# One gather of 8 KB rows per pick becomes two gathers of 4 KB rows, with a semaphore each

## The chip, the cores and the metric

The kernel runs on all 8 cores of one Trainium2 chip. Each core computes 32 of the 256 output rows of its own and exchanges nothing with the others: every core has its own copy of the inputs. The metric is device time in microseconds (us), of the slowest core.

## The reference, cut to what matters

Two transformer-like layers over 256 tokens of width 1024. Each layer is a token mixer (attention), and behind it a "PEER" mixer, which is where the change is. For each token, 8 heads choose 16 of 16384 experts each; expert e has one row `u[e]` and one row `v[e]`, 1024 float32 numbers (4 KB) each.

```python
def peer_ffn(h, w_q, sub_keys, u, v):
    def block(xb):
        q = (xb @ w_q).reshape(PEER_BLOCK, PEER_HEADS, 2, PEER_HALF)
        s = jnp.einsum('phcd,hckd->phck', q, keys)
        sv, si = lax.top_k(s, PEER_TOPK)                       # per half of the key
        ...
        top_s, top_pos = lax.top_k(cand, PEER_TOPK)            # 16 of 256 pairs
        experts = jnp.take_along_axis(cand_idx, top_pos, axis=-1)
        g = jax.nn.softmax(top_s, axis=-1)
        act = jax.nn.gelu(jnp.einsum('phkd,pd->phk', u[experts], xb))
        return jnp.einsum('phk,phkd->pd', g * act, v[experts])
```

So u is wanted first, for a dot product with the token's row; the gate that comes out of it scales v, which is summed up.

## The kernel before, in words

**Tiles and picks.** Tokens lie on partitions. In layer 0 a core works on 128 tokens (its own 32 and those that its second layer looks at), one token a partition, and makes 128 picks: pick k is "expert number k of every token", k = 16 x head + rank. In layer 1 only the core's own 32 tokens are left. They stand on the 128 partitions four times over, each copy with a quarter of the picks, so there are 32 picks there. In both layers a pick is one indirect DMA that GpSimd (POOL) issues at L625: it reads 128 expert numbers, one a partition, from the column `idx[:, k]`, and brings 128 rows of 8 KB, 1 MB in all. The host has put u and v side by side, so that a row of the table `uv[l]` is u[e] followed by v[e].

**Slots.** The rows land in one of `SLOTS` = 7 places of 8 KB per partition in turn. `slot(i)` gives the two halves of the place of pick i, `slot(i)[0]` for u and `slot(i)[1]` for v. Each place has a semaphore `slot_full[s]`, raised when the whole gather has landed.

**One pick through the engines.** VectorE (DVE) waits for `slot_full` and multiplies u with the token's row and sums, in one instruction (L1161, `pick_dots`). ScalarE (ACT) turns that dot into a gate: gelu (L789), times the softmax weight (L790), and writes the gate on the diagonal of a 128x128 matrix (`diag`, L797). TensorE (PE) waits for `diag_ready` and multiplies that matrix with the v half, which adds gate x v to the sum in PSUM (`add_picks`: L1577 in layer 0, L1572 in layer 1). Its end raises `pick_used`. POOL waits for `pick_used` of the pick that had the slot seven picks earlier, and then issues the next gather into it.

**Exceptions at the ends.** The last pick of layer 0 doesn't go over PE: DVE multiplies v with the gate and adds the PSUM sum, in two halves (L1185). Ahead of the last picks PE runs a few idle transposes (`warm`, L1546).

**Routing.** The numbers in `idx` come from DVE: `routed` finds the top 16 of a head (some 8 us of small instructions, L1099 to L1143). DVE's program alternates: routing of head h+1, then the 16 dots of head h. Its queue is written by hand, as are those of the others; all run in program order.

**Weights.** The weights of the matrix products are loaded by SyncE (SP) into rings (L563), in layer 0 all before the picks but for a group that waits for `pick_used` of the pick before the last two (ahead of L563's second loop); they are blocks of 128 x 16 KB. At the very start of the kernel the first blocks come in quarters of 128 x 4 KB (L560), and the inputs x in rows of 4 KB.

## Time and profile before

| | us |
|---|---|
| median of 3 runs | 697.23 (696.71 to 697.60) |
| the profiled execution, its own time | 702.65 |
| its span on the slowest core (core 5) | 700.5 |
| spans of the 8 cores | 686.4 to 700.5 |
| 128 picks of layer 0, first gather issued to last dot started | 121.6 to 544.1 |
| 32 picks of layer 1, the same | 585.2 to 691.2 |

All times "at" some microsecond count from the span's start on core 5. The DMA share is the mean busy share of the core's 16 DMA engines; GB/s is what they moved. Idle time of an engine is named with what ended it ("released by").

### The profile page before, as it was taken

The page shows a single profiled execution, that of the slowest core. Times are in us where ns is not written, and L with a number is a line of the kernel's source. Part 1 is how long each engine was busy: PE and PEld are TensorE (multiplying, and loading weights), DVE is VectorE, ACT ScalarE, POOL GpSimd, SP SyncE. Part 2 cuts the span into 40 slices and gives each one's busy share as a digit, 9 for nine tenths or more (in the row PEclk, how much of TensorE's full clock was granted, in tenths as well). Part 3 has the DMA queues.
Part 4 walks back from the last instruction along what each step waited for, and adds up shares of the span by engine and source line. Part 5 has one row for each costly group of instructions (what it writes and reads, how often), then busy time and mean ns, then how long its engine had stood idle before and what let it go on. Part 6 is the DMA issues. An engine that isn't in the chain of part 4 may idle for free.

```text
span 700.5 us, 6154 instructions; the slowest of 8 cores (686.4 to 700.5 us)
## 1 busy us (share of the span) xinstructions
PE 476.3 (68%) x1879; PEld 238.9 (34%) x1879; DVE 367.4 (52%) x951; ACT 252.2 (36%) x706; POOL 172.7 (25%) x172
## 2 busy tenths in 40 slices
PE   7999999898567476486495386386565987423333
PEld 4787656873122132132132132132121643201001
DVE  3778324762654653744743743834333438747443
ACT  4697321134242242242333332432223342524222
POOL 1000000324323223233233142152320003252420
PEclk9999999999979979979989899899999998555555
DMA  8996999979999999999999999999998999999994
GB/s 238 327 315 223 302 310 276 292 222 313 330 310 320 334 320 333 332 326 331 332 327 338 328 309 333 332 330 322 327 335 300 302 335 332 330 335 334 342 322 143
DMA packets 28930, 217.93 MB, mean 311 GB/s; under 512 B 3297, under 2 KB 3809, under 8 KB 5729
## 3 DMA queue, kind: packets, MB, share of 16 engines
q0 software_dynamic: 23040, 167.78, 72.4%
q1 hardware_dynamic: 5762, 49.70, 22.6%
q8 instruction: 15, 0.25, 0.1%
q14 instruction: 17, 0.14, 0.1%
q10 hardware_dynamic: 96, 0.07, 0.0%
HBM read 217.40 MB, written 0.13 MB: 311 GB/s over the span
## 4 chain that ended last, share of the span: by engine, by line
DMA 41%; PE 32%; DVE 12%; issue 8%; ACT 6%; POOL 1%; ACTq 0%; DVEq 0%; POOLq 0%
DMA slots<-uv,route 40%; PE ps_lg L1577 10%; PE ps_mm L1497 4%; PE ps_mm L1385 2%; PE ps_mm L1321 1%; ACT L789 1%; PE ps_mm L1327 1%; PE ps_lg L1572 1%; PE ps_mm L1324 1%; ACT diag L797 1%; PE ps_mm L1508 1%; ACT gates L790 1%; DVE product L1161 1%; DVE route L1134 1%; DVE route L1137 1%
## 5 line engine op out<-in xcount | busy, mean ns | idle before, releaser
L1577 PE MATMUL ps_lg<-slots,diag 128*128 128x512 f32 x508 | 252.6, 637 | 138.9 <-ACT diag L797 137.5
L1161 DVE SCALAR_TENSOR_TENSOR product<-slots,h_rows 128x1024 bf16<-128x1024 f32 x160 | 194.1, 1225 | 241.9 <-DMA slots<-uv,route 241.9
L625 POOL DMA_INDIRECT slots<-uv,route x160 | 168.2, 1051 | 453.8 <-PE ps_lg L1577 270.0
L1577 PEld LDWEIGHTS ps_lg<-slots,diag 128*128 128x128 f32 x508 | 95.0, 200 | 295.2 <-ACT diag L797 206.3
L789 ACT ACTIVATE gates<-dots 128x1 f32<-128x1 f32 x160 | 32.0, 200 | 262.1 <-DVE product L1161 259.6
L1572 PE MATMUL ps_lg<-slots,diag 128*32 128x256 f32 x256 | 32.8, 626 | 61.8 <-ACT diag L797 61.8
L797 ACT ACTIVATE diag<-cf,gates 128x128 f32<-128x128 f32 (+1 forms) x159 | 61.2, 385 | 5.2
L790 ACT ACTIVATE gates<-gates,route 128x1 f32<-128x1 f32 x160 | 47.1, 294 | 5.2
L1572 PEld LDWEIGHTS ps_lg<-slots,diag 128*32 128x32 f32 x256 | 7.1, 141 | 86.6 <-ACT diag L797 86.4
L968 DVE TENSOR_TENSOR w_lo<-ring,w_hi 128x1024 fp32r<-128x1024 f32 x24 | 28.7, 1221 | 7.9 <-ACT w_hi L659 7.8
L659 ACT ACTIVATE w_hi<-ring 128x1024 fp32r<-128x1024 f32 x24 | 24.5, 1052 | 0.7 <-DMA ring<-w 0.7
L789 ACT ACT_TABLE_LOAD x10 | 12.8, 1283 | 31.8 <-DVE product L1161 31.8
L1321 PE MATMUL ps_mm<-w_hi,h_hi 128*128 128x512 f32 x48 | 20.4, 426 | 0.3 <-ACT w_hi L659 0.3
L1324 PE MATMUL ps_mm<-w_hi,h_lo 128*128 128x512 f32 x48 | 19.5, 406 | 0.0
L955 DVE TENSOR_TENSOR h_t<-ps_lg,cf 128x512 f32<-128x512 f32 x6 | 4.1, 692 | 23.6 <-PE ps_lg L1297 23.5
L1497 PEld LDWEIGHTS ps_mm<-h_t,ring_behind 128*128 128x128 f32 x128 | 15.6, 202 | 0.5 <-issue 0.5
L1497 PE MATMUL ps_mm<-h_t,ring_behind 128*128 128x128 f32 x128 | 15.8, 284 | 0.0
L1327 PE MATMUL ps_mm<-w_lo,h_hi 128*128 128x512 f32 x48 | 14.2, 402 | 0.4 <-DVE w_lo L968 0.4
L1385 PE MATMUL ps_mm<-ring,mix_t 128*128 128x512 f32 x32 | 14.1, 594 | 0.0
L1023 DVE TENSOR_REDUCE neg_max<-ps_lg 128x2 f32<-128x512 f32 x8 | 5.5, 690 | 14.8 <-PE ps_lg L1443 14.8
L1161 DVE DVE_READ_ACCUMULATOR product<-slots,h_rows 128x1 f32 x160 | 13.2, 82 | 0.0
L659 ACT ACTIVATE h_t<-ps_mm 128x256 f32<-128x256 f32 x8 | 3.1, 382 | 26.8 <-PE ps_mm L1497 21.6
(231 smaller groups left out, 516.0 us busy)
## 6 DMA issues: line engine op xcount, KB each, us to landing
ring<-w SPq DMA_DIRECT2D x13, 2048.0 KB, 11.6
ring_behind<-w SPq DMA_DIRECT2D x5, 2048.0 KB, 21.5
ring<-w SPq DMA_DIRECT2D x8, 512.0 KB, 13.4
slots<-uv,route POOLq DMA_INDIRECT x160
keys<-keys_t SPq DMA_DIRECT2D x2, 1024.0 KB, 14.5
slots<-w SPq DMA_DIRECT2D x1, 2048.0 KB, 12.9
h_t<-x_t SPq DMA_DIRECT2D x2, 512.0 KB, 7.8
xo<-x SPq DMA_DIRECT2D x1, 512.0 KB, 12.6
```

The lines of the kernel that those rows point to most:

```text
L625: pool.indirect_dma_start(out=slots[:, s * 2 * D:(s + 1) * 2 * D], out_offset=None, in_=uv[l], in_offset=bass.IndirectOffsetOnAxis(ap=idx[ ...
L659: return act.activation(dst, src, ACT.Copy, scale=scale)
L789: link(act.activation(gates[:, k:k + 1], dots[:, k:k + 1], ACT.Gelu_apprx_tanh))
L790: ins = act.activation(gates[:, k:k + 1], gates[:, k:k + 1], ACT.Copy, scale=weight[:, k:k + 1])
L797: act.activation(diag[:, i % DIAGS, 0:width], spread, ACT.Copy, scale=gates[:, k:k + 1]).then_inc(diag_ready, 1)
L968: dve.tensor_tensor(lo, raw, hi.bitcast(F32), ALU.subtract).then_inc(w_lo_ready, 1)
L1161: dve.scalar_tensor_tensor(out=product[:, k % 2, :], in0=slot(i)[0], scalar=1.0, in1=h_rows[:], op0=ALU.mult, op1=ALU.mult, accum_out=dots ...
L1321: pe.matmul(bank, rows_hi[:, c], hi[:, c], start=(c == 0 and not begun), stop=False)
L1385: ins = pe.matmul(begun["out", half], mix_t[:, c], w[:, c], start=False, stop=(c == C - 1))
L1497: ins = pe.matmul(bank[:, b * P:(b + 1) * P], w[:, c, at:at + P], h_t[:, 0, c, :], start=(c == 0), stop=(c == C - 1))
L1572: ins = pe.matmul(ps_lg[j * OWN:(j + 1) * OWN, 0, 0:PART], diag[:, i % DIAGS, 0:OWN], slot(i)[1][:, j * PART:(j + 1) * PART], start=(k == ...
L1577: ins = pe.matmul(ps_lg[:, half, :], diag[:, i % DIAGS, :], slot(i)[1][:, half * COLS:(half + 1) * COLS], start=(k == 0), stop=(k == last))
```

## The change

Every pick becomes two indirect DMAs of 128 rows of 4 KB. The host lays the tables one behind the other (u in rows 0 to 16383, v in rows 16384 to 32767), the first DMA fetches row e into the slot's first half, and the second, with the same index column and an offset of `EXPERTS * D` elements, row 16384 + e into the second half. Each half has a semaphore of its own, `u_in[s]` and `v_in[s]`. DVE waits for `u_in` ahead of the dot; PE waits for `v_in` as well as for `diag_ready`; DVE waits for `v_in` ahead of the last pick's sum. Nothing is added to POOL's waits: both DMAs stand behind the wait for the slot.

```diff
-        slot_full = [sem(f"slot_full{s}") for s in range(SLOTS)]
+        u_in = [sem(f"u_in{s}") for s in range(SLOTS)]
+        v_in = [sem(f"v_in{s}") for s in range(SLOTS)]
...
                         s = i % SLOTS
-                        pool.indirect_dma_start(out=slots[:, s * 2 * D:(s + 1) * 2 * D], out_offset=None, in_=uv[l],
-                                                in_offset=bass.IndirectOffsetOnAxis(ap=idx[:, k:k + 1], axis=0))\
-                            .then_inc(slot_full[s], 16)
+                        pool.indirect_dma_start(out=slot(i)[0], out_offset=None, in_=uv[l],
+                                                in_offset=bass.IndirectOffsetOnAxis(ap=idx[:, k:k + 1], axis=0)).then_inc(u_in[s], 16)
+                        pool.indirect_dma_start(out=slot(i)[1], out_offset=None, in_=uv[l],
+                                                in_offset=bass.IndirectOffsetOnAxis(ap=idx[:, k:k + 1], axis=0),
+                                                element_offset=EXPERTS * D).then_inc(v_in[s], 16)
...
-                    dve.wait_ge(slot_full[i % SLOTS], 16 * (i // SLOTS + 1))
+                    dve.wait_ge(u_in[i % SLOTS], 16 * (i // SLOTS + 1))
...
                 dve.wait_ge(last_gate, 1)
+                dve.wait_ge(v_in[LAST_PICK % SLOTS], 16 * (LAST_PICK // SLOTS + 1))
...
                     pe.wait_ge(diag_ready, used_events(i))
+                    pe.wait_ge(v_in[i % SLOTS], 16 * (i // SLOTS + 1))
...
-        "uv0": np.concatenate([a["peer_u"][0], a["peer_v"][0]], axis=1),
-        "uv1": np.concatenate([a["peer_u"][1], a["peer_v"][1]], axis=1),
+        "uv0": np.concatenate([a["peer_u"][0], a["peer_v"][0]], axis=0),
+        "uv1": np.concatenate([a["peer_u"][1], a["peer_v"][1]], axis=0),
```

POOL's queue at the first picks, before: the first seven gathers wait for their indices or for a weight block to be done with, the eighth for a used slot.

```order
L625 DMA slots<-uv,route 128x2048 [waits idx_ready] x2
L625 DMA slots<-uv,route 128x2048 x3
L625 DMA slots<-uv,route 128x2048 [waits mm_done] x2
L625 DMA slots<-uv,route 128x2048 [waits pick_used]
L625 DMA slots<-uv,route 128x2048 [waits pick_used,idx_ready]
```

The same queue after, the last three of those picks. L626 is the u gather and L628 the v gather.

```order
L626 DMA slots<-uv,route 128x1024 [waits mm_done]
L628 DMA slots<-uv,route 128x1024
L626 DMA slots<-uv,route 128x1024 [waits pick_used]
L628 DMA slots<-uv,route 128x1024
L626 DMA slots<-uv,route 128x1024 [waits pick_used,idx_ready]
L628 DMA slots<-uv,route 128x1024
```

The waits stand on the u gather alone; the v gather follows it, so POOL's queue has two DMAs where it had one, 320 in all.

PE's queue at the end of layer 1, before: the last two picks with the six idle transposes between them, then the final sum of squares.

```order
L1572 MATMUL ps_lg<-slots,diag 32x256 [waits diag_ready]
L1572 MATMUL ps_lg<-slots,diag 32x256 x3
L1546 MATMUL ps_pv<-cf 128x128 x6
L1572 MATMUL ps_lg<-slots,diag 32x256 [waits diag_ready]
L1572 MATMUL ps_lg<-slots,diag 32x256 x3
L1660 MATMUL ps_mm<-sums,fold 128x1 [waits sq_done,mm_out]
```

The same rows after.

```order
L1577 MATMUL ps_lg<-slots,diag 32x256 [waits v_in4,diag_ready]
L1577 MATMUL ps_lg<-slots,diag 32x256 x3
L1550 MATMUL ps_pv<-cf 128x128 x6
L1577 MATMUL ps_lg<-slots,diag 32x256 [waits v_in5,diag_ready]
L1577 MATMUL ps_lg<-slots,diag 32x256 x3
L1665 MATMUL ps_mm<-sums,fold 128x1 [waits sq_done,mm_out]
```

Nothing changed its place; the first matmul of each pick waits for one thing more.

## Rows read from the trace of the kernel before

**Rows 1.** The page: DMA busy share by slices, then the queue of the gathers.

```profile
DMA  8996999979999999999999999999998999999994
q0 software_dynamic: 23040, 167.78, 72.4%
```

**Rows 2.** The page: the chain that ended last, shares of the span by engine.

```profile
DMA 41%; PE 32%; DVE 12%; issue 8%; ACT 6%; POOL 1%; ACTq 0%; DVEq 0%; POOLq 0%
```

**Rows 3.** Waits, 162 to 540 us: who waited for whom, total us, times, longest.

```profile
POOL slots L625 <- PE ps_lg L1577: 249.3, 111, 11.5
DVE product L1161 <- DMA slots<-uv,route: 184.8, 96, 3.3
PE ps_lg L1577 <- ACT diag L797: 134.3, 76, 8.7
```

**Rows 4.** Timeline of DVE, layer 0's steady part: start, us, [idle before].

```profile
518.66 1.22 DVE L1161 SCALAR_TENSOR_TENSOR product<-slots,h_rows 128x1024 bf16<-128x1024 f32 x1 [1.92 <-DMA slots<-uv,route]
...
544.12 1.22 DVE L1161 SCALAR_TENSOR_TENSOR product<-slots,h_rows 128x1024 bf16<-128x1024 f32 x1 [2.07 <-DMA slots<-uv,route]
```

**Rows 5.** The chain in order of time: start, us, what.

```profile
205.20 8.75 DMA slots<-uv,route
...
526.17 17.92 DMA slots<-uv,route
```

**Rows 6.** Windows: span; busy PE, PEld, DVE, ACT, POOL; PE clock, DMA share, GB/s.

```profile
200.00:540.00 340.00, 220.18 (x441) 82.36 (x440) 168.79 (x389) 108.91 (x342) 106.26 (x105) 0.93 0.99 328
600.00:680.00 80.00, 29.64 (x230) 8.63 (x226) 46.25 (x117) 26.30 (x85) 29.17 (x24) 0.52 0.99 335
10.00:24.00 14.00, 13.75 (x50) 10.43 (x49) 9.36 (x19) 10.03 (x18) 0.00 (x0) 1.00 1.00 308
36.00:50.00 14.00, 14.00 (x69) 11.68 (x68) 11.47 (x18) 13.66 (x20) 0.00 (x0) 1.00 1.01 312
202.00:218.00 16.00, 14.97 (x33) 6.23 (x31) 6.34 (x11) 4.49 (x15) 7.57 (x8) 0.93 0.96 296
218.00:246.00 28.00, 14.12 (x29) 4.74 (x28) 15.84 (x50) 7.88 (x24) 7.54 (x8) 0.98 0.99 331
```

**Rows 7.** DMA packets of the windows 10 to 24 us and 36 to 50 us.

```profile
DMA packets 1292, 4.31 MB, mean 308 GB/s; under 512 B 142, under 2 KB 270, under 8 KB 1292
DMA packets 547, 4.37 MB, mean 312 GB/s; under 512 B 64, under 2 KB 64, under 8 KB 320
```

**Rows 8.** Timeline of the end of layer 0, one instruction a row.

```profile
545.38 0.20 ACT L789 ACTIVATE gates<-dots 128x1 f32<-128x1 f32 x1 [2.34 <-DVE product L1161]
545.62 0.29 ACT L790 ACTIVATE gates<-gates,route 128x1 f32<-128x1 f32 x1
545.95 1.41 DVE L1185 SCALAR_TENSOR_TENSOR xo<-slots,gates,ps_lg 128x512 f32<-128x512 f32 x2 [0.60 <-ACT gates L790]
```

**Rows 9.** Timeline of the end of layer 1: last two picks.

```profile
688.76 1.22 DVE L1161 SCALAR_TENSOR_TENSOR product<-slots,h_rows 128x1024 bf16<-128x1024 f32 x1 [1.24 <-DMA slots<-uv,route]
691.22 1.23 DVE L1161 SCALAR_TENSOR_TENSOR product<-slots,h_rows 128x1024 bf16<-128x1024 f32 x1 [1.23 <-DMA slots<-uv,route]
691.97 1.54 PE L1546 MATMUL ps_pv<-cf 128*128 128x128 f32 x6
693.45 1.08 PE L1572 MATMUL ps_lg<-slots,diag 128*32 128x256 f32 x8
```

**Rows 10.** Timeline of POOL: first and last of six stalls, then layer 1's start.

```profile
190.03 0.94 POOL L625 DMA_INDIRECT slots<-uv,route  x1 [2.01 <-PE ps_lg L1577]
202.46 0.94 POOL L625 DMA_INDIRECT slots<-uv,route  x1 [11.49 <-PE ps_lg L1577]
...
457.44 1.58 POOL L625 DMA_INDIRECT slots<-uv,route  x1 [11.14 <-PE ps_lg L1577]
...
586.42 0.94 POOL L625 DMA_INDIRECT slots<-uv,route  x1 [0.27 <-issue]
587.63 0.94 POOL L625 DMA_INDIRECT slots<-uv,route  x1 [0.27 <-issue]
```

**Rows 11.** POOL's gathers: all 160 (ns min/median/max), then by lines 162 to 540 us.

```profile
L625 POOL DMA_INDIRECT slots<-uv,route x160: 932/937/1980, 121.6 to 673.3; - x160
L625 POOL DMA_INDIRECT slots<-uv,route x117 | 120.4, 1029 | 251.5 <-PE ps_lg L1577 249.3 <-issue 2.1
```

**Rows 12.** The first transfer of the kernel, on an otherwise idle chain.

```profile
0.75 2.96 DMA cf<-consts
```

## Prediction

> **What bounds the kernel now.** I read the page first, then the chain of waits, then windows of the stage of the picks, and last the timelines of its two ends. The slices [rows 1] show the 16 DMA engines at nine tenths or more nearly everywhere, and the gathers' queue holds 167.78 MB, 160 gathers of 1 MB. The chain is DMA for 41% of the span [rows 2]. The waits of layer 0's picks form a ring: POOL waits 249.3 of 378 us for PE to free a slot, PE waits for ACT's diagonal, ACT for DVE's dot, and DVE 184.8 us for the gather [rows 3]. A ring in which everyone waits is either bound by its latency or by one member that is always busy. Here it is the second: the DMA share is 0.99 from 200 to 540 us and from 600 to 680 us, at 328 and 335 GB/s [rows 6], and one gather takes 17.92 us from issue to landing [rows 5], while picks come every (544.12 - 518.66) / 8 = 3.18 us [rows 4]. So 5.6 gathers stand in line at a time, and the line is the bound. The rule that follows for the change: something that only makes a pick's path shorter gives nothing while the line is full; it pays at the two places where the line ends, and where it runs thin. Something that makes a byte dearer pays or costs 160 times.
>
> **Part A, u before v at the ends of the layers: -2.8 us.** Of a pick's 3.18 us on the DMA engines, u takes the first half, 1.6 us. So the last dot of layer 0 starts 1.6 us earlier against v's landing. Today DVE's final sum starts 545.95 - 544.12 = 1.83 us after that dot's start, behind dot, gelu and gate [rows 4, 8]; with u early those 1.83 us shrink to 0.2 behind v. What is late next is nothing else: the sums of the earlier picks move by the same 1.6 us, as each is bound by its own dot and diagonal, and so do the last weight loads, that wait for a used pick. Gain 1.6. In layer 1 the last two gathers land 691.22 - 688.76 = 2.46 us apart, so half is 1.2 us; PE's last matmuls start 2.23 us after the dot [rows 9], of which v's landing leaves 1.0. The idle transposes end just ahead of them, but stand behind the previous pick's matmuls, which move too. Gain 1.2. If one engine's share of v lags, v and not the gate is late, so 0 to 3.4 (1.83 bounds the first, half a transfer the second at 3.18 us a pick).
>
> **Part B, the same 1.6 us at the thin places: -1 us.** Layer 0 has six stalls, the first at 190.03 to 202.46 us and the last ahead of 457.44, in which DVE routes a head, no slot comes free and POOL idles 11.49 to 11.14 us [rows 10]. The line falls from 17.9 us to 8.75 [rows 5], and the 16 us behind the stall run at 296 GB/s, the 28 us behind these at 331 [rows 6]: (331 - 296) / 331 x 16 = 1.7 us lost in this, the thinnest, and less in the others. Slots come free 1.6 us earlier after the change, so some of it returns. Against that stands POOL: two gathers back to back are 2 x (587.63 - 586.42) = 2.42 us of POOL per pick where one was 1.21 [rows 10], so the line refills slower after a stall. By the mean of 1.03 us in layer 0 [rows 11] and 0.27 between two, a pick wants 2.6 us, 82% of its 3.18. That still hides behind the DMA line, whose 3.18 us are longer; cover gone, it would cost the difference. Bounds -4 to +4, I take -1.
>
> **Part C, 4 KB rows instead of 8 KB: +11 us.** The bytes are the same, the packets of the rows double, from 20480 to 40960, and the packets that raise semaphores double too. No gather of 4 KB rows is in this trace. The nearest rows: from 10 to 24 us all packets are under 8 KB, (1292 - 270) of them the 4 KB rows of x and of the first weight quarters, and the engines, full at 1.00, move 308 GB/s [rows 6, 7]. From 36 to 50 us nearly all bytes come in 16 KB rows of the same weights on the same queue, at 312 GB/s [rows 6, 7]. That pair says 4/308 = 1.3%. The other pair, 4 KB rows at 308 against the gathers of 8 KB at 328, says 6.5%, but it also changes the access pattern and the stage. On 167.78 MB / 328 GB/s = 511 us of gathers, 1.3% is 6.6 us and 6.5% is 33 us. The low end is 0, since 8 KB rows at 328 to 335 beside 16 KB rows at 312 show that fewer, larger packets need not go faster. I take 11 us, 2.2%: nearer to the first pair, which differs in little but the row size, and above it, because these rows are scattered. A gain is excluded for the bytes are the same and nothing else on the engines is taken away.
>
> The Trainium skill (DMA: Bandwidth & Descriptors, section Why small descriptors are slow) gives each packet a fixed overhead of about 3 cycles beside one per 32 bytes. By that 4 KB twice is 262 beats against 259, 1.2%, and as an estimate from that page Part C would be 6 us and the whole +2. The windows above can neither confirm nor refute it; their closer pair has 1.3%.
>
> **Part D, waits and instructions: 0.** PE waits for `v_in` besides `diag_ready`: the diagonal is ready 2.2 us behind u's landing and v is down 1.6 us behind it, so the diagonal stays last. Behind PE's wait stand the next picks' matmuls and, in layer 0's first heads, queries and scores, all of which have the margin of 0.6 us. POOL gets no wait; behind its v gather stands the next u gather. DVE's new wait at the last pick is in Part A. A second reading of the index column is inside POOL's 0.94 us.
>
> **Sum.** -2.8 - 1 + 11 = +7.2 us. The profiled execution took 702.65 us (span 700.5 and 2.15 around it) and would be 709.9. It is 5.4 us over the median; the terms are work on the same 160 picks, so I carry the difference over: 697.23 + 7.2 = **704.4 us**.
>
> **Rivals.**
> 1. *The bytes bind, not the packets.* Part C is 0, A and B remain: 697.23 - 3.8 = 693.4, faster. For it: 16 KB rows are not faster than 8 KB rows in rows 6, so something that counts bytes seems to set the rate. Against it: the 4 KB stretch is the slowest full stretch of the group. It decides from where C is below 3.8 us, 0.7%.
> 2. *Scattered 4 KB rows run like the 4 KB stretch.* C is 33 us: 697.23 + 33 - 3.8 = 726. For it the 308 GB/s; against it that 16 KB rows in the next stage had no more than 312.
> 3. *POOL becomes the member that is always busy.* From 3.18 / 2 - 0.27 = 1.32 us a gather its line takes the DMA's place. Its gathers stretch while DVE is busy, up to 1.98 us [rows 11], the mean is 1.03. At a mean of 1.5 the 160 picks cost 160 x (3.54 - 3.18) = 58 us: 751. Against it: a mean 0.3 us below the point.
> 4. *u does not come first.* The two gathers of a pick are issued 1.21 us apart and could be served side by side; then u lands with v, the ends give nothing, and what is left is Part C: 697.2 + 11 = 708. Against it: both go through one queue, and gathers land in order with 5.6 in line.
> 5. *Each gather has a fixed part that nothing hides.* The first transfer, alone, took 2.96 us [rows 12]; were about 2.4 us of that fixed and serial, 160 more gathers would cost 384 us: 1080. Against it: the gathers land every 3.18 us though each is 17.9 us under way, so fixed parts overlap. The Trainium skill (same page, section Rules for kernel authors) says to coalesce small transfers and asks for 1 MiB or more a DMA for bandwidth, which speaks against this change; by the trace that holds where a transfer stands alone.
>
> **How the numbers follow.** The forecast, C between 0.8 and 3.5%, 0.50; rival 1, 0.26; rival 2, 0.12; rival 3, 0.05; rival 4, 0.05; rival 5, 0.02. The measurement can tell about 0.2% from no change, 695.8 to 698.6 us. Faster is most of rival 1 and a corner of the forecast, 0.23; within 0.2%, 0.11; slower the rest, 0.66. The range takes rival 1 with B's good end below, 692, and C at 4.5% (23 us, less 3.8) above, 717; it leaves out half of rival 2 and more, rivals 3 and 5.
>
> **What would show it.** Part A: on the timeline of both ends, the gate of the last pick done at or before v's landing; the final sum under 0.4 us behind it. Part B: GB/s behind the stall against the 28 us after. Part C: GB/s at a DMA share of 0.99 from 200 to 540 us; 321 would be the forecast, 328 rival 1, 308 rival 2. Rival 3: POOL's idle time goes, the DMA share drops below 0.95. Rival 4: DVE's dots start less than 1 us ahead of v's landing. I am wrong above all if scattered 4 KB rows are not slower at all, or if POOL's gathers stretch as they double.

## The result and the profile after

| | us | cores 0 to 3 | cores 4 to 7 |
|---|---|---|---|
| before, median of 4 runs | 697.41 (696.71 to 702.40) | | |
| after, median of 4 runs | 756.84 (750.00 to 772.89) | 747.0 | 723.4 |
| forecast | 704.4 (692 to 717) | | |

The ratio is 1.078 (95% interval 1.072 to 1.084): by the medians 59 us longer where 7 were forecast, and outside the range. The ratio is taken over the fast executions alone, so that of 772.89 us, in which one die had a granted clock of 0.78, is not in it; the median of the other three is 752.67, 55 us longer. The last two columns are medians over the runs of the median core of each die. In nearly every execution of a kernel with 320 gathers the median core of one die takes 10 to 57 us longer than that of the other (two executions, one of e2 and one of e13, are the exception), always of the same die on a given chip; so both dies are told apart below, as the *long* and the *even* die.

The changed kernel's page, its slowest core (core 0 of the execution of 750.0 us): the slices of the DMA engines, their packets, the gathers' queue, and the chain by engine.

```profile
DMA  9996988856989999999999989999998899999992
GB/s 259 324 323 242 289 300 250 274 169 222 306 243 294 327 323 309 319 293 315 319 308 318 318 240 317 311 299 305 324 320 290 247 328 324 328 306 327 312 327 104
DMA packets 51972, 217.96 MB, mean 291 GB/s; under 512 B 5857, under 2 KB 6369, under 8 KB 49249
q0 software_dynamic: 46080, 167.79, 70.2%
PE 28%; DMA 26%; POOL 16%; issue 10%; DVE 10%; ACT 5%; another core or an unknown queue 3%; ACTq 0%; DVEq 0%; POOLq 0%
```

The same slices of the kernel before:

```profile
GB/s 238 327 315 223 302 310 276 292 222 313 330 310 320 334 320 333 332 326 331 332 327 338 328 309 333 332 330 322 327 335 300 302 335 332 330 335 334 342 322 143
```

Against these and [rows 1, 2]: the bytes are the same and q0 has twice the packets, as the change says. But from the tenth slice on, where before stays at 300 GB/s or more up to the last, the slices now fall to 222, 243, 240 and 247, and DMA has gone from 41% to 26% of the chain. POOL has risen from 1% to 16% in it, "issue", time in which an engine waited for nothing that the profile shows, from 8% to 10%, and 3% go to another core or an unknown queue, which before does not have.

The stage of the picks, 200 to 540 us, core 0 of the long die and core 6 of the even one (PE, PEld, DVE, ACT and POOL busy; granted clock, DMA share, GB/s):

```profile
200.00:540.00 340.00, 208.71 (x394) 78.54 (x392) 163.78 (x392) 101.62 (x316) 214.26 (x198) 0.87 0.97 305
```

```profile
200.00:540.00 340.00, 222.22 (x425) 82.29 (x423) 164.98 (x383) 104.96 (x327) 229.36 (x210) 0.89 0.98 317
```

Core 6 has 317 GB/s at a share of 0.98 where before had 328 at 0.99 [rows 6]; core 0 has 305. POOL is busy for twice the time of before.

POOL on core 0 around one stall (two gathers from the run of them, the last one before the stall, and the first two behind it; in brackets the idle time before each and what ended it):

```profile
401.76 1.80 POOL L626 DMA_INDIRECT slots<-uv,route  x1 [0.31 <-issue]
403.87 0.94 POOL L628 DMA_INDIRECT slots<-uv,route  x1 [0.30 <-issue]
...
422.80 0.93 POOL L628 DMA_INDIRECT slots<-uv,route  x1 [0.30 <-issue]
435.60 1.78 POOL L626 DMA_INDIRECT slots<-uv,route  x1 [11.87 <-PE ps_lg L1582]
437.68 0.94 POOL L628 DMA_INDIRECT slots<-uv,route  x1 [0.30 <-issue]
```

Between two stalls POOL issues one gather 0.30 us after the last and waits for no slot. It looks like rival 3. The waits of ACT from 110 to 690 us say something else (what waited for what, us in total, times, longest). On core 0:

```profile
ACT gates L792 <- DVE product L1164: 157.0, 67, 6.5
ACT gates L792 <- issue: 89.8, 31, 4.6
...
ACT h_t L662 <- remote: 28.2, 3, 11.3
```

and on core 6:

```profile
ACT gates L792 <- DVE product L1164: 263.1, 117, 4.6
```

On the long die ACT stands still with nothing of its own core in the profile that releases it (the rows "issue" and "remote" together, the latter being another core or an unknown queue), 120 to 198 us on each of its four cores, and PE and DVE do so too (51 to 59 us, 51 to 94 us); on the even die it is 1 us at the most, on any engine. In the profile of before the sums are 0 to 11 us.

So there are three suspects: POOL's time (P), the DMA line (rows of 4 KB, or how the tables lie), and something that holds up one die (S).

### The profile page after: what moved, and what is told of

Its sections match the earlier page's. It is cut to its first block, busy times and chain, and to the rows that moved or that the text cites. A ratio compares the mean times of both kernels' runs of the same rounds, so it can differ in the third digit from the quotient of the medians.

```text
span 748.2 us, 6473 instructions; the slowest of 8 cores (714.9 to 748.2 us)
## 1 busy us (share of the span) xinstructions
PE 494.1 (66%) x1879; PEld 245.8 (33%) x1879; DVE 368.1 (49%) x951; ACT 251.4 (34%) x706; POOL 355.4 (48%) x332
## 4 chain that ended last, share of the span: by engine, by line
PE 28%; DMA 26%; POOL 16%; issue 10%; DVE 10%; ACT 5%; another core or an unknown queue 3%; ACTq 0%; DVEq 0%; POOLq 0%
DMA slots<-uv,route 23%; POOL slots L628 9%; PE ps_lg L1582 8%; POOL slots L626 8%; PE ps_mm L1501 3%; DMA ring<-w 3%; PE ps_mm L1389 2%; ACT L792 2%; PE ps_mm L1325 1%; PE ps_mm L1331 1%; PE ps_mm L1328 1%; PE ps_mm L1512 1%; ACT diag L800 1%; PE ps_lg L1577 1%
## 5 line engine op out<-in xcount | busy, mean ns | idle before, releaser
L1582 PE MATMUL ps_lg<-slots,diag 128*128 128x512 f32 x508 | 268.0, 672 | 151.7 <-ACT diag L800 103.5
L626 POOL DMA_INDIRECT slots<-uv,route x160 | 169.0, 1056 | 275.7 <-DVE route L1075 116.6
L1582 PEld LDWEIGHTS ps_lg<-slots,diag 128*128 128x128 f32 x508 | 100.7, 211 | 317.7 <-ACT diag L800 159.2
L628 POOL DMA_INDIRECT slots<-uv,route x160 | 181.9, 1137 | 48.8 <-issue 48.8
L662 ACT ACTIVATE h_t<-ps_mm 128x256 f32<-128x256 f32 x8 | 3.0, 381 | 41.5 <-remote 28.2
L1512 PE MATMUL ps_mm<-ring,h_t 128*32 128x512 f32 x80 | 12.5, 765 | 4.1 <-DMA ring<-w 4.1
L611 POOL COPY route<-xo 32x256 f32<-32x256 f32 x4 | 1.6, 392 | 26.6 <-ACT xo L662 26.4
```

Of the source, the lines that this page charges most:

```text
L626: pool.indirect_dma_start(out=slot(i)[0], out_offset=None, in_=uv[l], in_offset=bass.IndirectOffsetOnAxis(ap=idx[:, k:k + 1], axis=0)).the ...
L628: pool.indirect_dma_start(out=slot(i)[1], out_offset=None, in_=uv[l], in_offset=bass.IndirectOffsetOnAxis(ap=idx[:, k:k + 1], axis=0), ele ...
L1582: ins = pe.matmul(ps_lg[:, half, :], diag[:, i % DIAGS, :], slot(i)[1][:, half * COLS:(half + 1) * COLS], start=(k == 0), stop=(k == last))
```

## The experiments

Each kernel is compared with the kernel before on its own chip; there were five chips, on which the kernel before had 692.4, 709.1, 701.3, 690.3 and 694.1 us (7, 11, 13, 7 and 17 runs). On the second of them it has a long die itself, by 20 us. "Even" and "long" are medians of the two dies' median cores. "Side by side" is the table of before, from which the v gather takes `element_offset=D`.

| run | gathers | time, us (before on that chip) | even die (before) | long die (before) |
|---|---|---|---|---|
| e1 side by side | 320 | 730.8 (692.4) | 694.5 (683.4) | 718.2 (685.0) |
| e2 64 rows of 8 KB, twice | 320 | 932.9 (692.4) | 875 | 917 |
| e3 half the bytes, two gathers | 320 | 690.8 (692.4) | 654.2 | 683.4 |
| e4 half the bytes, one gather | 160 | 573.2 (692.4) | 564.1 | 562.5 |
| e5 the changed kernel | 320 | 760.2 (709.1) | 711.8 (684.2) | 748.1 (704.5) |
| e6 side by side, one semaphore | 320 | 753.1 (709.1) | 703.7 (684.2) | 739.5 (704.5) |
| e7 every second pick in two | 240 | 720.5 (709.1) | 690.7 (684.2) | 714.7 (704.5) |
| e8 last pick of a layer in two | 162 | 709.6 (709.1) | 682.2 (684.2) | 705.2 (704.5) |
| e9 side by side | 320 | 739.7 (701.3) | 705.6 (691.1) | 728.7 (695.1) |
| e10 the changed kernel | 320 | 747.2 (701.3) | 721.0 (691.1) | 738.9 (695.1) |
| e11 four memsets a pick | 160 | 698.1 (701.3) | 693.0 (691.1) | 693.2 (695.1) |
| e12 128 crumbs of 64 bytes a pick | 320 | 740.9 (701.3) | 709.6 (691.1) | 724.1 (695.1) |
| e13 16 crumbs a pick | 320 | 735.5 (690.3) | 689.9 (684.0) | 726.0 (684.5) |
| e14 five memsets a pick | 160 | 689.1 (690.3) | 685.5 (684.0) | 686.1 (684.5) |
| e15 seven memsets a pick | 160 | 730.0 (690.3) | 712.2 (684.0) | 711.1 (684.5) |
| e16 v one row further on | 320 | 738.6 (690.3) | 695.6 (684.0) | 719.9 (684.5) |
| e17 v 8192 rows further on | 320 | 735.3 (694.1) | 696.1 (684.0) | 721.1 (688.2) |
| e18 last pick of a layer in two | 162 | 693.1 (694.1) | 684.0 (684.0) | 687.2 (688.2) |

### First look: the layout, and what halves and doubles

e1, the changed kernel with the tables as they were.

```diff
-                                                element_offset=EXPERTS * D).then_inc(v_in[s], 16)
+                                                element_offset=D).then_inc(v_in[s], 16)
-        "uv0": np.concatenate([a["peer_u"][0], a["peer_v"][0]], axis=0),
+        "uv0": np.concatenate([a["peer_u"][0], a["peer_v"][0]], axis=1),
```

> The changed kernel with one thing put back: the tables lie side by side as before, so that u and v of an expert are one stretch of 8 KB, and the two gathers take its halves. Theory P (GpSimd issues 320 gathers without a pause and leaves the line of gathers short before each routing stall) and theory R (rows of 4 KB move slower) leave this at the time of the changed kernel, 750 to 761 us. Theory L (two tables 64 MB apart are worse for the memory than one stretch) gives back most of the loss: under 720 us.

e2, the kernel before with each gather cut the other way, into 64 rows of 8 KB and 64 more (the second half takes the first half's experts, so its sums differ from the reference's).

```diff
+                        for half in range(2):
+                            rows = slice(half * (P // 2), (half + 1) * (P // 2))
-                        pool.indirect_dma_start(out=slots[:, s * 2 * D:(s + 1) * 2 * D], ...
-                                                in_offset=bass.IndirectOffsetOnAxis(ap=idx[:, k:k + 1], axis=0))\
+                            pool.indirect_dma_start(out=slots[rows, s * 2 * D:(s + 1) * 2 * D], ...
+                                                    in_offset=bass.IndirectOffsetOnAxis(ap=idx[0:P // 2, k:k + 1], axis=0))\
```

> The kernel before, with each gather cut the other way: two gathers of 64 rows of 8 KB, 320 in all, on one semaphore. [...] Rows stay 8 KB and the bytes the same; only the number of gathers doubles. Theory P, if a gather of 64 rows costs GpSimd the same 1.2 us: 740 us or more; if it costs GpSimd half: no change, 697 us. Theory R: 697 us whatever GpSimd does. The time of one gather on GpSimd, from the trace, tells which case of P applies.

e3 and e4 fetch half of each row from the eighth pick on, in the changed kernel (2 x 2 KB) and in the kernel before (4 KB); the dots and sums are then taken over what the slot held.

```diff
-out=slot(i)[0], out_offset=None, in_=uv[l],
+out=slot(i)[0][:, 0:D if i < SLOTS else D // 2], out_offset=None, in_=uv[l],
```

> The changed kernel with half the bytes: from the eighth pick on both gathers bring rows of 2 KB only, the rest of a slot keeps old data. GpSimd still issues 320 gathers. Theory P: the picks are bound by two issues of about 1.29 us, so layer 0's 128 picks need at least 330 us and the total falls little, to 650 to 700 us. Theory R: the DMA line halves, the total falls to where PE and the routing bind, under 620 us.

> The kernel before with half the bytes: from the eighth pick on the one gather brings rows of 4 KB (u only), the v half keeps old data. The same bytes as in the run with two thin gathers, with 160 gathers instead of 320. Both theories: bound by PE (about 2 us a pick), the routing and the rest, 560 to 620 us. Its distance to the run with two thin gathers is GpSimd's share alone; theory P wants 50 us or more of it, theory R less than 15 us.

**Measured.** e1 is 38 us over before and so 21 us nearer to it than the changed kernel of the first result (59 us); at 730.8 us it lies between the two forecasts. Its even die is only 11 us over. e2 shows another effect and settles nothing: with gathers into half of the partitions the cores move 230 to 271 GB/s from 200 to 540 us, at a DMA share of 1.01 to 1.02, and this hides whatever else it costs. e3 against e4, with the same bytes, is 118 us. Their chains:

```profile
PE 31%; POOL 30%; issue 17%; DVE 7%; ACT 6%; DMA 5%; another core or an unknown queue 4%; POOLq 0%; SPq 0%; ACTq 0%; DVEq 0%
```

```profile
PE 54%; DMA 16%; DVE 14%; issue 8%; ACT 6%; POOL 1%; ACTq 0%; DVEq 0%; POOLq 0%
```

With half the bytes two gathers a pick make POOL a bound (first line, e3), one does not (second, e4). I took that as support for P in the kernel with all its bytes. It isn't: halving the bytes takes away the cover, and says nothing on a pick that the line holds for 3.18 us. The runs with memsets below show it.

### How the time grows with the number of gathers

e5 is the changed kernel again. e6 is e1 with one semaphore for both gathers, so that DVE waits for v too. In e7 only the odd picks come in two, and in e8 only the last of each layer; tables side by side.

```diff
-                    dve.wait_ge(u_in[i % SLOTS], 16 * (i // SLOTS + 1))
+                    dve.wait_ge(slot_full[i % SLOTS], 32 * (i // SLOTS + 1))
-                    pe.wait_ge(v_in[i % SLOTS], 16 * (i // SLOTS + 1))
```

```diff
+                        if i % 2 == 0:
+                            pool.indirect_dma_start(out=slots[:, s * 2 * D:(s + 1) * 2 * D], ...
+                            continue
```

```diff
+                        if k < PICKS[l] - 1:
+                            pool.indirect_dma_start(out=slots[:, s * 2 * D:(s + 1) * 2 * D], ...
+                            continue
```

> The changed kernel itself, on the same chip as the three runs beside it, for their base. Expected 750 to 760 us. With the tables put side by side the cores of the undisturbed die took 694 us; if the layout is worth something by itself (theory L), the cores of this run's faster die take 710 us or more, if it was only another chip, 695.

> Two gathers of 4 KB rows from tables side by side, but both raise one semaphore, and DVE waits for both; PE's wait for v is gone. So u is not used before v. Theory P (the loss is in issuing 320 gathers): no better than with two semaphores, 725 to 740 us, and about 3 us worse at the two ends. Theory W (the second wait on PE and the split completion cost the time): back to 700 us.

> Tables side by side; only every second pick is cut into two gathers, the others are one gather of 8 KB rows: 240 gathers. Theory P with a threshold (GpSimd has time for the line until it needs more than a pick's 3.2 us, which 1.5 gathers of 1.29 us are well below): as before the change, 690 to 697 us. A cost that grows with each gather: half of the loss, 710 to 715 us.

> The kernel before with only the last pick of each layer cut in two, tables side by side, 162 gathers: Part A of the prediction alone. Expected -2.8 us against the kernel before (0.4%), 0 if u does not land ahead of v, and above 0 if two gathers of a pick cost the line anything.

**Measured.** On the even die e7 has 6.5 us for 80 more gathers, and side by side has 11 to 15 for 160 (e1, e9): about in proportion. On the long die ACT's idle time without a releaser grows with the gathers: 8 to 14 us a core with 162, 48 to 72 with 240, 143 to 199 with 320 (e1; 109 to 182 in e6 on the chip of e7). The time is not in proportion: the long die is 10 us over before in e7 and 35 in e6, on a chip whose long die was there before the change. On the slowest core e7 is 11 us over and e6 44. e6 has 19.5 us on the even die against the 11 to 15 of e1 and e9 on other chips, so u first seems to be worth some 5 to 8 us over a whole run. As a whole e6 is no better than side by side with two semaphores, so the second wait on PE isn't what costs.

### POOL's time alone

e9 and e10 are e1 and the changed kernel again, on one chip. e11 gives POOL the time of a second gather without the gather; e12 gives it the gather nearly without the bytes.

```diff
+                        for n in range(4):
+                            if i + n:
+                                pool.wait_ge(filled, 4 * i + n)
+                            pool.memset(filler[:], 0.0).then_inc(filled, 1)
```

```diff
+                        pool.indirect_dma_start(out=crumbs[:, s, :], out_offset=None, in_=uv[l],
+                                                in_offset=bass.IndirectOffsetOnAxis(ap=idx[:, k:k + 1], axis=0))\
+                            .then_inc(slot_full[s], 16)
-                    dve.wait_ge(slot_full[i % SLOTS], 16 * (i // SLOTS + 1))
+                    dve.wait_ge(slot_full[i % SLOTS], 32 * (i // SLOTS + 1))
```

> The changed kernel with the tables side by side, so that u and v of an expert are one piece of 8 KB again, beside the changed kernel itself on the same chip (next run). Theory L (the layout costs time of its own, because the two 4 KB rows of an expert lie 16 MB apart): this one is 15 to 20 us shorter than the next, on the undisturbed die too (694.5 against 711.8 us there, so far on different chips), and an 8 KB share of the packets takes about 397 ns against about 406. Rival C (the difference was the chip's): the two agree within 4 us on either die.

> The changed kernel itself, on the chip of the run before. Theory L: about 750 to 757 us, 712 to 723 us on the undisturbed die, the first gathers of layer 1 some 10 us later than with the tables side by side. Rival C: within 4 us of the run before.

> The kernel before with its 160 gathers of 8 KB rows, and four small memsets on GpSimd behind each (128x184, about 0.26 us each by the 526 ns of 128x512 and the 1794 ns of 128x2048, with what the semaphores between them take 1.1 to 1.4 us): GpSimd is as long over a pick as with two gathers, and nothing else changes, neither the number of transfers nor their rows. Theory P (the time of the second gather on GpSimd is what the undisturbed die pays): that die is 7 to 14 us longer than with the kernel before. Rival B (GpSimd's time hides, and what costs is the number of transfers or pieces): within 2 us of the kernel before. On the die that carries stalls which the profile puts down to nothing: theory S (they come with the number of gathers) expects none above the kernel before's, both dies within 3 us; its rival (they come with a GpSimd that does not rest) expects 20 to 35 us more on one die.

> The kernel before with its 160 gathers of 8 KB rows, and behind each a gather of the same experts' first 64 bytes into a spare tile (0.8% more bytes, 128 more descriptors), awaited on the same semaphore: 320 gathers with the bytes and the rows of before. Theory P: the undisturbed die is 7 to 14 us longer than before, as in the run before this one. Theory S: the other die is a further 20 to 35 us longer, its ScalarE and VectorE standing still for some 100 us and 30 us in small steps without a releaser; its rival: no more than the run before this one. If the bytes in small pieces were what costs (row size), this run would be the longest of the four, since 64-byte rows are the dearest per byte.

**Measured.** e11 is no slower: ratio 0.998 (0.995 to 1.001), and both dies are alike. Its POOL on core 1, the gathers and the memsets (busy time, mean ns):

```profile
L628 POOL DMA_INDIRECT slots<-uv,route x160 | 186.1, 1163 | 245.9 <-DVE route L1079 118.6 <-PE ps_lg L1584 83.8 <-issue 29.7
L634 POOL MEMSET filler<- 128x184 f32 x640 | 163.1, 255 | 27.7
```

POOL is busy for 349 us with its gathers and memsets, against 355 us in the changed kernel. A pick holds it for (186.1 + 163.1 + 29.7 + 27.7) / 160 = 2.54 us; the same sum is 2.83 us on core 0 of the changed kernel, so the likeness is not full, and e14 below, with 2.93, fills the gap. The line does not mind. The stage of the picks in e11, core 1, against [rows 6]:

```profile
200.00:540.00 340.00, 224.53 (x452) 84.71 (x451) 171.69 (x393) 108.78 (x341) 227.49 (x523) 0.92 0.99 328
```

P falls with this, and with e14 below. e12, with the bytes and rows of before and 0.8% more, is 40 us over, as e9 is with 38. What costs comes with a second *gather*, on either die (the even one is 18.5 us over). e12 leaves open whether it is the gather or its 128 descriptors, and I had put its small pieces too low.

e9 and e10 give the layout by itself: 15.4 us on the even die, 10.2 on the long one, and 7.5 in the kernel's time. (v of an expert is 64 MB away from its u in the change, not 16 as the expectation of e9 has it.) Their core 6 in the stage of the picks, e9 and then e10:

```profile
200.00:540.00 340.00, 219.22 (x431) 81.29 (x429) 167.56 (x387) 107.01 (x335) 238.49 (x209) 0.92 1.00 323
```

```profile
200.00:540.00 340.00, 219.28 (x418) 82.38 (x416) 162.06 (x378) 102.66 (x320) 224.79 (x207) 0.89 0.96 312
```

and what share of the engines' span the gathers' packets took, e9 (span 702.6) and e10 (719.2):

```profile
q0 software_dynamic: 46080, 167.79, 73.9%
```

```profile
q0 software_dynamic: 46080, 167.79, 71.6%
```

That is 519.2 and 514.9 us an engine: on core 6 the packets from the table laid one behind the other take no longer, but 204 us of the span lie outside them and not 183. On cores 4 and 5 of the same die it is otherwise. Core 4 in the same stage, e9 and then e10:

```profile
200.00:540.00 340.00, 220.14 (x430) 81.37 (x429) 166.38 (x386) 106.18 (x332) 229.18 (x209) 0.91 0.99 320
```

```profile
200.00:540.00 340.00, 217.93 (x412) 81.31 (x411) 160.94 (x377) 102.89 (x320) 219.31 (x204) 0.88 0.98 307
```

There the line stays nearly full and is slower: the gathers' packets take 73.7% of 707.3 us in e9, 521 us, and 72.8% of 728.4, 530 us, in e10. So the packed table costs by idle engines on one core and by longer packets on another.

### Where POOL does decide, what a gather costs, and what it is in the layout

e13 is e12 with 16 rows in place of 128 (`crumbs[0:16, s, :]`, `idx[0:16, k:k + 1]`); e14 and e15 are e11 with five and seven memsets. e16 keeps the changed kernel's gathers on a table in which v of an expert stands one row behind its u, and e17 puts it 8192 rows behind.

```diff
+def beside_next(u, v):
+    t = np.zeros((EXPERTS + AWAY, 2 * D), np.float32)
+    t[:EXPERTS, :D], t[AWAY:, D:] = u, v
+    return t
...
-                                                element_offset=EXPERTS * D).then_inc(v_in[s], 16)
+                                                element_offset=(2 * AWAY + 1) * D).then_inc(v_in[s], 16)
```

`AWAY` is 1 in e16 and `EXPERTS // 2` in e17. e18 is e8 again, in more runs.

> The kernel before, and behind each of its gathers one of 16 rows of 64 bytes, awaited on the same semaphore: 320 gathers with the bytes, the rows and (but for 16 per pick) the descriptors of before. Theory R (on the undisturbed die the DMA line pays, for what the pieces take: two of 4 KB 402 ns against 391 ns of one of 8 KB, and GpSimd's time hides): that die within 3 us of the kernel before, since this adds only some 10 ns per pick to each DMA engine. Rival G (each gather costs some 0.1 us of the line beyond its packets): 10 to 18 us longer, as with 128 rows of 64 bytes. On the other die, theory SG (the stalls come with the number of gathers): 15 to 30 us over the first, with idle times of ScalarE that have no releaser, some 50 us and more in all; theory SD (they come with the number of descriptors that GpSimd writes): none, both dies within 3 us.

> The kernel before with five memsets behind each gather in place of four: GpSimd takes at the least 2.6 us for a pick where it was 2.29 with four and 2.48 with two gathers. Theory H (the line of 3.18 us per pick hides it): within 0.5% of before on both dies. Rival T (a threshold lies between 2.3 and 2.6 us, because GpSimd has to catch up behind each of some ten stalls of 11 us: 16 picks x 2.65 + 11 = 53.4 against 50.7 us a round): 10 to 25 us longer on both dies.

> Seven memsets behind each gather: GpSimd takes at the least 3.2 us for a pick, more than the line's 3.18. Every theory expects it longer here: by the round, 16 x 3.2 + 11 = 62 us against 50.7, ten rounds, so 60 to 110 us, on both dies alike. It gives the slope behind the threshold, and with the run before the place of it. It also tells whether a GpSimd that never rests brings the stalls of one die: expected none, since four memsets brought none.

> The changed kernel's two gathers, from a table in which the row of expert e holds its u and the v of expert e - 1, so that v of an expert starts 12 KB behind its u: near, but not one piece. Theory N (distance is what costs): as with the tables side by side, the undisturbed die 10 to 16 us over the kernel before, the whole 30 to 40 us over. Theory O (one piece is what counts): as the changed kernel, 27 to 31 us and 45 to 55 us over.

> As the run with v one row further on, but with v of expert e 8192 rows further on (64 MB and 4 KB behind its u, as far as in the changed kernel), in rows that hold u of one expert and v of another: every gather still draws its 128 rows of 4 KB from a table with rows of 8 KB. Theory N (distance costs): as the changed kernel, the undisturbed die 27 to 31 us over the kernel before. Rival W (what costs is that a gather's rows lie in a table of half the width, 64 MB of rows of 4 KB): as with v near, 10 to 16 us over on the undisturbed die.

> The kernel before in which the last pick of each layer alone comes in two gathers, u first, tables side by side (162 gathers). Part A of the prediction: 2.8 us shorter (1.6 at the end of layer 0 and 1.2 at the end of layer 1), 0.2 of it given back as each of the two gathers adds 1.2 us to GpSimd; ratio about 0.996. The rival (u and v of a pick land together, or another thing ends the layer): within 0.1%.

**Measured, POOL.** e14 is at 0.998 (0.996 to 1.001): nothing is lost yet with at least 2.6 us of POOL per pick, 2.93 by the sum of e11, more than the changed kernel's 2.83. e15, whose gathers start at least 3.21 us apart, is at 1.053 (1.046 to 1.060), 27 to 28 us on the dies. The place lies between these two, and the line's own 3.18 us with it; the size, 40 us, was forecast at 60 to 110, since POOL's waits for a slot are used up first. Its gathers on core 3, beside e11's:

```profile
L628 POOL DMA_INDIRECT slots<-uv,route x160 | 169.4, 1059 | 157.2 <-DVE route L1079 118.1 <-issue 38.0 <-PE ps_lg L1584 1.1
```

It waits 1.1 us for PE to free a slot, in e11 83.8. Both dies are alike in both, so a POOL that never rests doesn't make the long die.

e15 has a second lesson. Its core 1:

```profile
200.00:540.00 340.00, 218.81 (x427) 80.48 (x425) 166.27 (x384) 106.07 (x329) 284.68 (x828) 0.91 0.98 319
```

POOL sets the pace here (284.7 us busy, 1 MB in 3.21 us is 327 GB/s), and the DMA share is 0.98 all the same. The gathers' packets take 72.9% of 709.3 us there, 517 us, and 72.8% of 686.1, 499.5 us, in e14, for the same rows: packets that come less tightly take longer, and a full share does not prove that the line is the bound.

**Measured, the gather itself.** e13 settles it. With 160 extra gathers of 1 KB each the even die is 5.9 us over before, and the long one 41.5. The waits of ACT in e13, core 1 of the even die and core 7 of the long one (in this one execution the even die is long too, at a granted clock of 0.795 against 0.859, yet without any such idle time):

```profile
ACT gates L793 <- DVE product L1165: 240.3, 110, 6.4
ACT h_t L663 <- PE ps_mm L1501: 34.1, 7, 11.3
```

```profile
ACT gates L793 <- DVE product L1165: 205.4, 92, 7.3
ACT gates L793 <- issue: 31.0, 14, 3.1
ACT h_t L663 <- remote: 30.6, 2, 19.1
```

With nearly empty gathers, too, the rows without a releaser ("issue" and "remote") come to 71 to 104 us on each core of the long die, and to none on the even one. So the stalls come with the gathers as such, theory SG, and not with POOL's time; the bytes and most of the descriptors are not needed for them. (A second gather also raises its semaphore once more; no run takes the two apart. On the even die the 5.9 us lie between the two forecasts, within 3 and 10 to 18.) On the clock it is (735.5 - 690.3) / 160 = 0.28 us per extra gather, nearly all of it on one die. What holds that die up, and why always the same one on a chip, no run shows.

**Measured, the layout.** e16 and e17 are both 12 us over before on the even die, as side by side is, where the changed kernel is 28 to 30 over (e5, e10). So it is neither that u and v of an expert are no longer one piece, nor that they lie far apart: in e17 they lie as far apart as in the change. What is left is rival W: in e16 and e17 a gather draws its 4 KB rows from a table whose rows are 8 KB apart, in the changed kernel from 64 MB in which they are packed one on the other. Core 1 of e17, in the stage of the picks:

```profile
200.00:540.00 340.00, 217.99 (x437) 81.10 (x436) 169.61 (x389) 108.43 (x338) 234.82 (x206) 0.93 0.99 326
```

The line is back at 0.99 and 326 GB/s. That the packing of the rows is what counts is shown, by e9 and e10 on one chip and by e16 and e17 on two others; whether by the 4 KB between rows or by the smaller range of 64 MB, and how it slows the engines, is not.

**Measured, u first at the ends.** e18 is at 1.001 (0.999 to 1.003), no gain. DVE at the end of layer 0 on its core 7:

```profile
531.11 1.23 DVE L1169 SCALAR_TENSOR_TENSOR product<-slots,h_rows 128x1024 bf16<-128x1024 f32 x1 [1.76 <-DMA slots<-uv,route]
...
532.36 1.23 DVE L1169 SCALAR_TENSOR_TENSOR product<-slots,h_rows 128x1024 bf16<-128x1024 f32 x1
...
534.66 1.50 DVE L1194 SCALAR_TENSOR_TENSOR xo<-slots,gates,ps_lg 128x512 f32<-128x512 f32 x2 [1.07 <-PE ps_lg L1588]
```

u does come first: the last dot starts 1.25 us after the one before it (1.3 to 2.1 on the other cores), where it was 2.5 to 3.8 on the cores of before. But the sum then waits 1.07 us for PE, which is still at the *previous* pick: 3.55 us from that pick's dot to the end of its matmuls. It is so on five of the eight cores; on the other three the gate is last, as before. From that dot to the sum it is 3.57 us at the median of the cores, 4.59 before, so the end of layer 0 gains 1.0 us and not 1.6; layer 1 has 1.42 us between its last two dots and had 2.48. Of these 2 us the even die shows 2.0 on one chip (e8) and 0 on the other.

## Why the prediction was wrong, point by point

**The step that failed** is the weighing of rival 5, "each gather has a fixed part that nothing hides", and with it the list of parts: nothing in A to D costs a gather as such. The argument against it, that fixed parts overlap on the line, holds on the even die, where an added gather costs 5.9 / 160 = 0.04 us (e13). It says nothing of what a gather does elsewhere. On the long die it is 0.26 us each, 41.5 us for 160, and the metric is the slowest core. The price of 2.4 us in rival 5 was wrong; the kind of the cost was right. And it is no fixed price: e18 with 2 more gathers has none of it, and e7 with 80 more pays 11 us, 0.14 each, its rows included.

**What was not costed: the packed tables.** Part C asked how a row of 4 KB fares and took the place of the rows for given. The change lays them packed, and that is 15 us on the even die (e10 less e9; e16 and e17 without it) and 7.5 in the kernel's time.

**Part C, row size, had the right sign and met its number by luck.** Side by side, near or away, the even die is 11.1, 14.5, 11.6 and 12.1 us over (e1, e9, e16, e17), the forecast 11. But that is the rows and the added gathers together. On e16's chip 5.9 of the 11.6 come with a nearly empty gather already (e13), so if the two add up 5.7 are left for the rows, half of the 11. The packets' time (q0 share times span, median of cores 0 to 3) says much the same: 496.5 us in e14, 502.8 in e13, 510.3 in e16, so 7.5 for the rows. That agrees with the estimate of 6 us from the Trainium skill (DMA: Bandwidth & Descriptors, section Why small descriptors are slow), whose 3 cycles a packet make 1.2%. The test that I named, 321 GB/s at 0.99, comes near to e9's 323 at 1.00; but it can't tell the rivals apart across chips, as e16 and e17 have 326 to 329 on their even dies, rival 1's 328, where kernels with gathers of 8 KB rows on the same chips have 332 to 339 (e14, e18). The change itself has 317 and 305: there the packing and the stalls come on top. The pair of windows behind the 1.3% was also less clean than it is put: in that of 36 to 50 us 320 of the 547 packets are under 8 KB [rows 7], so its 16 KB rows hold at most 227 x 16 KB, 85% of the bytes.

**Part B, POOL's 2.6 us a pick still hides: right**, by e11 and e14. I lost faith in it on the profile after, which shows POOL busy back to back and in the chain, and on e3; both were the wrong evidence. The gain of 1 us in the thin places can't be told apart. u first over all picks seems to be worth 5 to 8 us once two gathers are paid for (e6 against e1, e9, e16 and e17, on other chips), more than the 3.8 of Parts A and B together; their bounds allow for it. (Their good end, 2.8 and 4, would have put the lower end of the range at 690.4, not 692.)

**Part A was too high, and narrowly missed its own sign.** It wanted the final sum under 0.4 us behind v. In the changed kernel, core 6, the last dots of layer 0 and the sum:

```profile
550.48 1.23 DVE L1164 SCALAR_TENSOR_TENSOR product<-slots,h_rows 128x1024 bf16<-128x1024 f32 x1 [1.44 <-DMA slots<-uv,route]
...
553.02 1.23 DVE L1164 SCALAR_TENSOR_TENSOR product<-slots,h_rows 128x1024 bf16<-128x1024 f32 x1 [1.31 <-DMA slots<-uv,route]
...
554.85 1.41 DVE L1189 SCALAR_TENSOR_TENSOR xo<-slots,gates,ps_lg 128x512 f32<-128x512 f32 x2 [0.60 <-ACT gates L793]
```

The sum starts 1.83 us behind the dot, released by the gate, as in [rows 4, 8] and as Part A had it; what counts is where v lands in between. The gathers' queue has its last packet between 553.8 and 554.0 us:

```profile
q0 software_dynamic: 1, 0.00, 0.3%
```

That is 0.8 to 1.0 us behind the dot's start, and the same on the other cores; before, the last packet comes 0.3 to 0.4 us ahead of it (0.8 on core 5). So u leads v by some 1.2 us and not 1.6, near the 0.94 + 0.30 = 1.24 us by which POOL issues the two apart, and the sum starts some 0.9 us behind v's last packet, 0.5 to 0.6 behind the time at which, by the same 0.3 to 0.4 us, an engine can act on it. Split alone (e18), the last picks gain 2 us where I had 2.8, also because "what is late next is nothing else" was wrong: PE's matmuls of the pick before are.

**Part D, the waits at 0**: nothing speaks against it. **Rival 3** looked true and wasn't: its place, 3.18 us a pick, lies where e14 and e15 put it, but the gathers didn't stretch to it, their means are 1.06 and 1.14 us.

**The sum of the change** on the chip of e9 to e12: on the even die rows and gathers 14.5, packing 15.4, together the 29.9 measured; the long die has 738.9 - 695.1 = 43.8. The kernel's time, which is the slowest core's, is 45.9 us over: 38.4 with the second gathers side by side (e9), and 7.5 for the packing. On the chip of e13 and e16 the nearly empty gathers alone are 45.2 over, and full ones 48.4. So in the metric the gathers as such are most of the loss. In the first result it was 59; the runs on other chips have 45.9 and 51.1 (e10, e5), and why they differ is open.

## What to carry to other kernels

Splitting a gather costs little on the DMA line, and POOL's time stays free while it is shorter than the line's; but the gathers have a price that no engine's row shows, 0.28 us each for 160 more here, on the slowest core of eight, so the number of gathers is worth saving for its own sake. The Trainium skill (DMA: Bandwidth & Descriptors, section Rules for kernel authors) says to coalesce small transfers and asks for 1 MiB or more a DMA for bandwidth; these runs agree, as cutting gathers of 1 MB into two of 512 KB was 38 us longer (e1, e9). Rows of 4 KB did better in a table of rows of 8 KB than packed, wherever the other half of their expert stood (e9, e16, e17 against e10). Before you blame an engine that has become busy, give it the same busy time without the work: four and five memsets a pick told in two runs what the chain of waits and the back-to-back rows told wrongly.

## What the runs showed of the hardware that I had not expected

- One die of the chip is held up, the more the more gathers there are: ACT, PE and DVE stand idle without a releaser on its four cores (in the changed kernel ACT 120 to 198 us on each, and 1 us at most on each of the other four). All five chips of the experiments do it, three on cores 0 to 3 and two on cores 4 to 7.
- Scattered rows of 4 KB from a table packed in 64 MB moved at 307 to 319 GB/s on the even die (e10), some cores with idler engines (share 0.96) and some with longer packets (0.98); the same rows from a table of 8 KB rows at 320 to 323 on the same chip (e9, 0.99 to 1.00) and 326 to 329 on others (e16, e17).
- A gather of 64 rows into half of the partitions holds POOL as long as one of 128 (mean 1064 ns in e2), and the line moves 230 to 271 GB/s with it at a share of 1.01 to 1.02.
- A DMA share of 0.98 came with a line that POOL's pace held to 319 GB/s (e15).
- One gather of 256 rows of 4 KB, which would split the rows and not the gathers, wasn't tried.
